# The second layer's two transposes per tile as DMA transposes on SP, the stores on GpSimd's queue

### Which function is being tuned?

```python
def cmlp_mixer(h, w_in, ln_g, ln_b, w_spatial, b_spatial, w_out):
    u, v, gate = jnp.split(h @ w_in, 3, axis=-1)          # each 1024 wide
    v = layernorm(v, ln_g, ln_b)
    ...
    mixed = jnp.einsum('gts,bnsgd->bntgd', ws, vg) + bs.T[:, :, None]
    z = u * mixed.reshape(bsz, t, CMLP_WIDTH) * jax.nn.silu(gate)
    return z @ w_out, v

# in trunk, per layer, and at the end
h = rmsnorm(x, norm_g[i])
x = x + y
return rmsnorm(x, norm_final), ...
```

### What does the change do?

The normalised tile and the gated product are now transposed by DMA transposes that SP issues, from SBUF to SBUF, with a completion semaphore each (one for each of the two hTB buffers). The TensorE transposes, the PSUM bank of each and the two copies out of PSUM are gone, so the rotation of the banks changes too. Readers wait for the transfer's semaphore where they waited for the copy. The stores of y and of the sample's v rows move from SP to GpSimd's queue. In SP's program the first transpose stands after the three broadcast loads and before the loads of the output weights.

```diff
+        def mlp_hT(t):
+            sp.wait_ge(h2_act, 2 * t + 2)
+            if t == 2:
+                sp.wait_ge(gg_pe, 2)
+                sp.wait_ge(u0_pe, 2)
+            if t > 2:
+                sp.wait_ge(u_pe, 2 * (t - 2))
+            sp.dma_start_transpose(out=hTB[t % 2][:, :, :], in_=hB[:, :]).then_inc(hT2_in[t % 2], 16)
+
+        def mlp_zT(t):
+            sp.wait_ge(zb_dve, 4 * t + 4)
+            if t > 0:
+                sp.wait_ge(y_pe, 2 * t)
+            sp.dma_start_transpose(out=zT[:, :, :], in_=zb[:, :]).then_inc(zT_in, 16)
+
+        mlp_hT(0)
         for m in range(24, 32):
             load_wB(m)
-        for t in range(NT):
-            if t == 0:
-                sp.wait_ge(vn_dve, 4)
-                sp.dma_start(out=vs_d, in_=vt[0][:, :]).then_inc(vs_out, 16)
-            sp.wait_ge(yo_dve, 2 * t + 2)
-            sp.dma_start(out=y_d[t * 128:(t + 1) * 128, :], in_=yo[:, :]).then_inc(y_out, 16)
+        for s in range(NT + 2):
+            if 0 <= s - 2 < NT:
+                mlp_zT(s - 2)
+            if s + 1 < NT:
+                mlp_hT(s + 1)
...
         def mlp_u0(j):
             ps = fresh(pe, "u0", j)
             weights_B(0, 4 * j + 4)
-            pe.wait_ge(hT2_dve, 1)
+            pe.wait_ge(hT2_in[0], 16)
             project(ps, hTB[0], w_in_B, j * 512).then_inc(u0_pe, 1)
 
         def mlp_v(t, j):
             ps = fresh(pe, "vv", (t, j))
             weights_B(t, 12 + 4 * j)
-            pe.wait_ge(hT2_dve, t + 1)
+            pe.wait_ge(hT2_in[t % 2], 16 * (t // 2 + 1))
...
-        def mlp_zT(t):
-            fresh(pe, "zT", t)
-            pe.wait_ge(zb_dve, 4 * t + 4)
-            transposes8(banks_bf[bk("zT", t)], zb).then_inc(zT_pe, 1)
-
         def mlp_y(t, j):
             ps = fresh(pe, "y", (t, j))
             weights_B(t, 32)
-            pe.wait_ge(zT_act, t + 1)
+            pe.wait_ge(zT_in, 16 * (t + 1))
...
-                act.wait_ge(hT2_pe, t)
+                act.wait_ge(hT2_in[(t - 1) % 2], 16 * ((t - 1) // 2 + 1))
...
-            act.wait_ge(zT_pe, t + 1)
-            if t > 0:
-                act.wait_ge(y_pe, 2 * t)
-            act.activation(out=flat(zT), in_=banks_bf[bk("zT", t)][:, 0:1024], func=AF.Copy).then_inc(zT_act, 1)
...
-            dve.wait_ge(hT2_pe, t + 1)
-            if t == 2:
-                dve.wait_ge(gg_pe, 2)
-            if t > 2:
-                dve.wait_ge(u_pe, 2 * (t - 2))
-            dve.tensor_copy(out=flat(hTB[t % 2]), in_=banks_bf[bk("hT2", t)][:, 0:1024]).then_inc(hT2_dve, 1)
...
-                dve.wait_ge(zT_pe, t)
+                dve.wait_ge(zT_in, 16 * t)
...
+        def mlp_store(t):
+            pool.wait_ge(yo_dve, 2 * t + 2)
+            pool.dma_start(out=y_d[t * 128:(t + 1) * 128, :], in_=yo[:, :]).then_inc(y_out, 16)
+
         mlp_rs(0)
         for s in range(NT + 2):
             if s + 1 < NT:
                 mlp_rs(s + 1)
             if s < NT:
                 mlp_lnr(s)
+            if s == 1:
+                pool.wait_ge(vn_dve, 4)
+                pool.dma_start(out=vs_d, in_=vt[0][:, :]).then_inc(vs_out, 16)
             if 0 <= s - 2 < NT:
                 mlp_fin(s - 2)
+                mlp_store(s - 2)
```

More of the change, by code:

```diff
@@ L92, in bank_plan @@
                 uses += [("Ss", ((s - 2) * 7 + r, 0)), ("Ss", ((s - 2) * 7 + r, 1))]
-    uses += [("hT2", 0)]
     for s in range(NT + 2):
-        if 0 <= s - 2 < NT:
-            uses += [("zT", s - 2)]
         if 0 <= s - 1 < NT:
@@ L109, in bank_plan @@
         if s < NT:
-            if s + 1 < NT:
-                uses += [("hT2", s + 1)]
             uses += [("gg", (s, 0)), ("gg", (s, 1))]
@@ L294, in build @@
     h2_act, rs_pool = sem("h2_act"), sem("rs_pool")
-    hT2_pe, hT2_dve = sem("hT2_pe"), sem("hT2_dve")
+    hT2_in = [sem("hT2_in0"), sem("hT2_in1")]
     vv_pe, vt_act, bn_dve, lnr_pool, nmr_dve, vhat_act, vn_dve = [sem(n) for n in (
@@ L299, in build @@
     gg_pe, sg1_act, u0_pe, u0_dve, u_pe, u_dve = [sem(n) for n in ("gg_pe", "sg1_act", "u0_pe", "u0_dve", "u_pe", "u_dve")]
-    mix_pe, zb_dve, zT_pe, zT_act = sem("mix_pe"), sem("zb_dve"), sem("zT_pe"), sem("zT_act")
+    mix_pe, zb_dve, zT_in = sem("mix_pe"), sem("zb_dve"), sem("zT_in")
     y_pe, x2_dve, sq_act, yo_sum = sem("y_pe"), sem("x2_dve"), sem("sq_act"), sem("yo_sum")
@@ L335, in emptied @@
             "outs": lambda: (x1s_dve, t + 1),
-            "hT2": lambda: (hT2_dve, t + 1),
             "u0": lambda: (u0_dve, t + 1),
@@ L341, in emptied @@
             "mix": lambda: (zb_dve, 4 * t + 2 * j + 2),
-            "zT": lambda: (zT_act, t + 1),
             "y": lambda: (x2_dve, 2 * t + j + 1),
@@ L713, in _ @@
                 round_end(s, 6)
[L715 to L718, removed]
         def mlp_u0(j):
@@ L760, in mlp_y @@
             weights_B(t, 32)
-            pe.wait_ge(zT_act, t + 1)
+            pe.wait_ge(zT_in, 16 * (t + 1))
             project(ps, zT, w_out, j * 512).then_inc(y_pe, 1)
-        mlp_hT(0)
         for s in range(NT + 2):
@@ L767, in _ @@
             any2, any1, any0 = 0 <= t2 < NT, 0 <= t1 < NT, s < NT
-            if any2:
-                mlp_zT(t2)
             if any1:
@@ L783, in _ @@
             if any0:
-                if s + 1 < NT:
-                    mlp_hT(s + 1)
                 mlp_g(s, 0)
@@ L1296, in _ @@
                 round_end(s, 4)
-        def mlp_hT(t):
-            dve.wait_ge(hT2_pe, t + 1)
-            if t == 2:
-                dve.wait_ge(gg_pe, 2)
-            if t > 2:
-                dve.wait_ge(u_pe, 2 * (t - 2))
-            dve.tensor_copy(out=flat(hTB[t % 2]), in_=banks_bf[bk("hT2", t)][:, 0:1024]).then_inc(hT2_dve, 1)
         def mlp_u0(j):
```

### What does the profiler show before the change?

The page is one execution under the profiler, slowest core; times in us unless marked ns, Lnnn a source line. Parts: engine busy times, 40 slices in busy tenths (PEclk is TensorE's granted clock), DMA queues, the critical chain, the costliest instruction groups (busy, mean ns, idle before and its releaser), DMA issues.

```text
span 823.0 us, 12446 instructions; the slowest of 8 cores (814.8 to 823.0 us)
## 1 busy us (share of the span) xinstructions
PE 652.5 (79%) x3658; PEld 321.5 (39%) x3658; DVE 476.3 (58%) x872; ACT 384.0 (47%) x735; POOL 38.3 (5%) x111
## 2 busy tenths in 40 slices
PE   0646676857999999999998643379999999999984
PEld 0212232423555545455554321134444444444431
DVE  2343865726666666666667641256666766676664
ACT  2255445123555555555555541445445544454431
POOL 0000000000000000000000000001111111111110
PEclk9956696977999999999999867579999999999997
DMA  8679445565800000000002558400000100010001
GB/s 257 177 231 299 152 124 164 174 204 158 277 1 2 1 1 1 2 1 2 1 1 78 179 183 261 143 27 26 27 27 26 52 26 27 26 53 26 27 27 76
DMA packets 42291, 73.00 MB, mean 89 GB/s; under 512 B 3276, under 2 KB 20706, under 8 KB 42227
## 3 DMA queue, kind: packets, MB, share of 16 engines
q1 hardware_dynamic: 42227, 72.21, 27.2%
HBM read 53.86 MB, written 18.35 MB: 88 GB/s over the span
## 4 chain that ended last, share of the span: by engine, by line
PE 25%; DVE 22%; DMA 20%; issue 14%; ACT 12%; POOL 3%; SPq 2%; DVEq 1%; ACTq 1%; POOLq 0%
PE ps L494 20%; DMA sts<-main 8%; DMA main<-gla_w_in 5%; DVE main L1340 3%; DMA main<-cmlp_w_out 3%; DVE main L1357 2%; ACT main L874 2%; DVE main L1325 2%; DVE main L1363 2%; DVE main L1320 2%; DVE main L1178 2%; ACT L849 2%; PE ps L488 2%; DMA main<-gla_w_out 2%; DVE main L1374 2%
## 5 line engine op out<-in xcount | busy, mean ns | idle before, releaser
L494 PE MATMUL ps<-main 128*128 128x512 bf16 x2176 | 520.5, 396 | 28.6 <-DVE main L1035 11.8
L494 PEld LDWEIGHTS ps<-main 128*128 128x128 bf16 x2176 | 213.3, 101 | 305.3 <-issue 90.5
L488 PE MATMUL ps<-main 128*128 128x128 bf16 x680 | 53.1, 228 | 63.8 <-ACT main L957 29.3
L488 PEld LDWEIGHTS ps<-main 128*128 128x128 bf16 x680 | 44.6, 102 | 80.4 <-issue 72.9
L997 ACT ACTIVATE main<-main 128x512 f32<-128x512 f32 x34 | 21.4, 629 | 78.9 <-DVE main L1363 74.2
L1166 DVE SCALAR_TENSOR_TENSOR main<-main,ps 128x256 f32<-128x256 f32 x60 | 24.8, 476 | 49.8 <-PE ps L590 49.8
L849 ACT ACT_TABLE_LOAD x17 | 21.8, 1283 | 56.3 <-PE ps L494 56.3
L973 ACT ACTIVATE main<-main 128x512 f32<-128x512 f32 x34 | 25.8, 806 | 45.0 <-DVE main L1333 45.0
L1325 DVE BATCH_NORM_STATS2 main<-main 128x6 f32<-128x512 f32 x34 | 23.5, 690 | 30.6 <-ACT main L966 30.6
L802 ACT ACTIVATE main<-main 128x512 bf16<-128x512 f32 x32 | 21.3, 714 | 42.5 <-DMA main<-gla_w_in 35.5
L1035 DVE TENSOR_TENSOR main<-main 128x1024 bf16<-128x1024 f32 x16 | 19.4, 1223 | 35.0 <-DMA main<-gla_w_in 23.4
(11 more groups left out here) (124 smaller groups left out, 790.9 us busy)
## 6 DMA issues: line engine op xcount, KB each, us to landing
main<-gla_w_in SPq DMA_DIRECT2D x24, 512.0 KB, 7.2
main<-cmlp_w_in SPq DMA_DIRECT2D x24, 512.0 KB, 4.8
main<-x SPq DMA_DIRECT2D x17, 512.0 KB, 8.4
y<-main SPq DMA_DIRECT2D x17, 512.0 KB, 2.6
main<-st SPq DMA_DIRECT2D x16, 512.0 KB, 4.3
sts<-main SPq DMA_DIRECT2D x16, 512.0 KB, 5.1
main<-gla_w_out SPq DMA_DIRECT2D x8, 512.0 KB, 7.0
main<-cmlp_w_out SPq DMA_DIRECT2D x8, 512.0 KB, 7.1
```

The costliest lines, as they stand in the source:

```text
L488: last = pe.transpose(out=ps_bf[:, kt * 128:(kt + 1) * 128], in_=src[:, kt * 128:(kt + 1) * 128], identity=ident_bf[:, :])
L494: last = pe.matmul(ps[:, 0:512], lhsT=hT[:, kt, :], rhs=w3[:, kt, c0:c0 + 512], start=(kt == 0), stop=(kt == 7))
```

### How long did it take before?

| | |
|---|---|
| time, median of 3 | 824.86 us (824.48 to 827.8) |
| profiled execution | 824.75 us, span of the slowest core 823.0 us, of all cores 814.8 to 823.0 us |
| busy over the span | PE 652.5 us (79%), DVE 476.3 us (58%), ACT 384.0 us (47%), POOL 38.3 us (5%) |
| granted clock of TensorE, 0 to 100 us, 200 to 440 us, 480 to 520 us, 560 to 800 us | 0.76, 1.00, 0.67, 1.00 |
| from issue to landing, median: a store of y, a load of the second layer's output weights | 2.6 us, 7.1 us |

### Did it help?

Slower: a run takes 1.0% more time than it did.

The changed kernel took 835.09 us as the median (831.55 us the fastest of its runs), the kernel before 824.67 us in the same comparison: a ratio of 1.0104, 95% interval 1.0058 to 1.015. One of the four executions of the changed kernel, 858.85 us, fell in a slower state in which one die ran at a lower granted clock; the median counts it and the ratio leaves it out. The ratio stands for 8.6 us, the medians for 10.4: the changed kernel is slower by about 1%.

A forecast was written before the change was run, and what follows sets the result against it. The prediction took a ring through VectorE, ScalarE and GpSimd to bound the steady tile, not TensorE. It summed 824.9 + 8 (start) - 1.5 (first tiles) + 2 (end) to about 833.5 us and predicted 834 us, range 824 to 852.

The forecast's parts named there:

- A steady tile gains nothing: Second layer's steady tiles, 16.43 us each: removing TensorE's transposes and their PSUM copies was expected to gain about nothing.
- a ring through VectorE, ScalarE and GpSimd: Second layer's tiles: this ring ends last; VectorE's additions waited 0.2 us for TensorE, TensorE's spatial matmuls 9.5 us for one.
- The layer's start loses 7 to 9 us: Second layer's start: late first transpose delays VectorE's copy of u and the weight casts behind it, 7 to 9 us.
- the forecast's 515 us: Second layer's start: time at which the first transposed tile was expected, against 490.84 for the first transpose before.
- The two last stores and the last transpose cost 1 to 3 us: Kernel's end: the two last stores and the last transpose were expected to add 1 to 3 us.
- the 1.7 us of slack: Steady tiles: GpSimd's store may be 1.7 us slower than SP's 2.6 us without delaying the square that overwrites its buffer.
- the first tiles give back 1 to 2 us: Second layer's first tiles, which do wait for TensorE: expected to gain 1 to 2 us.
- The strongest case on the other side: Whole kernel: casts overlap, the start loses nothing, TensorE's relief shortens first and last tiles, 819 us; faster had 0.10.

### Why the time came out as forecast

The forecast was 834 us, slower, for a reason in three parts; 835.09 us was measured. The main cause of the loss is the start of the second layer, 6.0 of the 8.6 us that the layer lost: SP issued the first transpose too late.

1. *A steady tile gains nothing, because a ring through VectorE, ScalarE and GpSimd ends last, and TensorE's transposes and their copies lie beside it.* Right. In the trace the ring goes from VectorE's second output addition through ScalarE's square, GpSimd's two operations and VectorE's scaling, gating and statistics, then through GpSimd and ScalarE for the layer norm and VectorE's four operations of it, to the next such addition. The tile stayed at 16.5 us (214.4 us for 13 tiles before, 215.0 after), though TensorE had 24 us less to do in all (652.5 to 628.6 us busy): it waited longer for VectorE instead, 26.9 us over 16 tiles in place of 9.9 over 17 before the mixing matmuls of the second layer. That the ring is the cause, and not some cost of the transfers that happened to eat the gain, was shown by shortening the ring. With VectorE's two output additions and its final scaling cut to 16 of 512 columns, the changed kernel's tile fell from 16.54 to 14.55 us, transfers and all. The same cut in the kernel before gave 15.15 us, with no wait of TensorE before the mixing: only with the shorter ring were the transposes worth anything, 0.6 us a tile.

2. *The layer's start loses 7 to 9 us, because SP issues the first transpose behind the state store and three broadcasts, and VectorE's copy of u, which needs it, stands before weight casts.* The mechanism was right and is the main cause of the measured loss; the size was below the stated 7 to 9: 6.0 us, from 45.0 to 51.0 us between the first layer's last addition and tile 0's statistics. The transposed tile came somewhat sooner than forecast, 25.0 and 27.0 us after that addition on the two cores read, where the forecast's 515 us means 27.9. With that one transfer issued earlier, before the last loads ahead of the state store, the start took 44.9 us and the kernel 829.29 us in place of 835.09. The transfer's own time counted less: in the steady tiles it landed 3.2 us after its issue, at the start 6.75 us, behind the broadcasts. What counted was that it left about 15 us after its input was ready (on core 3 ScalarE had written the normalised tile at 483.1 us, and SP issued the transpose at 497.8), and that VectorE, which runs in order, then held casts behind it whose data had come. What moving VectorE's copy of u behind those casts would have saved was not measured.

3. *The two last stores and the last transpose cost 1 to 3 us.* Right in size, 2.5 us, and half right in kind. The last store cost 1.25 us: from the last scaling to the end it was 4.70 us before and 5.95 with GpSimd's store, and 4.71 again with the stores back on SP behind the right transpose. The store before it cost nothing there: it freed the output buffer 3.6 us after VectorE's scaling, against 2.8 us with the store on SP, but the tile's second square then waited for TensorE's last 16 matmuls in any case. The other 1.3 us came by a way that the forecast did not name. The last matmuls did not start later for the transfer, but after a pause of 6.5 us in place of 2.3 they took 6.2 us in place of 3.6, at a granted clock of 0.56 to 0.68. In the steady tiles the later release, 0.8 us, stayed inside the 1.7 us of slack that the forecast had read from the timeline. The Trainium skill, "DMA: Bandwidth & Descriptors", section "Latency and other measured facts", has the first byte at about 1 us for transfers issued by GpSimd and about 0.6 us for those issued by SP. The trace agrees in the difference, 0.4 us: a store took 3.0 us from issue to landing on GpSimd and 2.6 us on SP.

The forecast also let the first tiles give back 1 to 2 us; they gave 0.5. By the stretches of the second layer the sum is 8.6 us (6.0 - 0.5 + 0.6 + 2.5), where the forecast added up 8.5 (8 - 1.5 + 0 + 2). That the two agree so closely is luck: the start was put 2.0 us too high, and the three other terms together 2.1 us too low. The ratio of the runs, 1.0104, is 8.6 us as well. The two profiled executions lie further apart, 11.3 us: in them the first layer, whose work the change does not touch, ended at 482.0 us before and 485.8 after, medians of the cores. That end moved between 482.4 and 484.6 us in the other profiled executions, so this may be chance; it was not settled.

With the first transpose issued earlier and the stores back on SP, and the transposes still made by transfers, the kernel took 827.35 us, 1.002 of the kernel before (0.9992 to 1.0048): no gain and no certain loss, which is what the taking away of work beside the ring was worth here.

The strongest case on the other side, 819 us by a start without loss and shorter first and last tiles, did not come: even with the start mended, the first tiles gave 0.5 us.

### What carries over to other kernels?

An engine that is busy 189.3 of 200 us, as TensorE was in the steady tiles of core 3 of the kernel before, need not be what ends a tile: look who waits for whom at the joints, and cut a ring before taking work from the engine beside it. When an operation moves to an engine that issues in order, place each transfer by the time at which its input is ready, against every wait that stands before it: one transfer behind a store and three broadcasts cost 6 us here, and one store's wait ahead of a transpose cost 89 us (829 to 918 us). The last store of a kernel is waited for, so a slower way to issue it counts there (1.25 us) even if it is free in every tile before.

### What did the runs show of the hardware?

A DMA transpose of 128 x 1024 bf16 from SBUF to SBUF kept SP's queue for 1.22 to 1.25 us in the steady tiles and landed 3.2 us after its issue, the median of 34. It moves in small pieces: the packets under 512 B went from 3,276 to 39,180 with 34 transposes, some 1,056 each (the number is the same with the stores on SP), and the DMA share of core 3 from 0.08 to 0.28 between 590 and 790 us, with no harm seen to the tile.

GpSimd's issue of a 512 KB store took 0.60 us and began 0.56 us after VectorE's last record; SP's took 0.34 us and began 0.09 us after it.

TensorE with more pauses ran slower at times. On the slowest core of the changed kernel, after the 2.02 us of idle time before 643.13 us, its first matmuls were 0.43 us apart, at a granted clock of 0.51 from 644 to 647 us, which is the lower of its two levels (1.2 and 2.4 GHz); from 647 us on it was 1.00, and the 64 matmuls took 15.66 us. After a pause of 0.34 us before 659.56 us, 64 took 13.98. A pause of 2.04 us before 593.73 us had no such effect: the granted clock was 1.00 from there to 608 us. On core 3 it fell from 1.00 to 0.98 between 590 and 790 us. The ring hid it: the tile was 16.43 us all the same. At the end of the kernel nothing behind it hides it. After a pause of 6.47 us the last 16 matmuls of core 3 ran at 0.50 for their first 4.8 us and took 6.18 us; before the change, after a pause of 2.27 us, they took 3.61 us at 1.00. On two other cores of the kernel before, pauses of 2.3 and 2.4 us were followed by 0.68 and 5.2 to 5.3 us.
